# Placing the rounded operands of a split fp32 matmul: buffers at multiples of 256 bytes, token chunks unevenly spaced

**Trace summary.** One profiled execution on the slowest core, in us unless ns is written; L12 is line 12 of the kernel. 1 busy time (PEld: TensorE's weight loads), 2 busy tenths in 40 slices (PEclk: granted clock), 3 DMA queues, 4 the chain that ended last, 5 costly groups with the idle time before them and its releaser, 6 DMA issues.

```text
span 1544.1 us, 24155 instructions
## 1 busy us (share of the span) xinstructions
PE 1501.7 (97%) x8496; PEld 1300.1 (84%) x8496; DVE 1267.8 (82%) x1538; ACT 1106.0 (72%) x1399; POOL 42.8 (3%) x66
## 2 busy tenths in 40 slices
PE   8998999999899899999999999999999999999997
PEld 8888899998888878888888888888888888888786
DVE  5634766666865879999999999999999999999997
ACT  6435644444755758788788888788788788788786
POOL 1000000000001000000000000000000000000000
PEclk9998999999999999999999999999999999999999
DMA  9441655673534549999999999999999999999992
GB/s 367 140 144 55 191 191 192 218 285 112 221 133 150 200 191 356 389 398 381 369 391 381 369 383 383 375 384 374 376 383 371 371 385 376 377 382 371 397 372 99
DMA packets 57173, 462.54 MB, mean 300 GB/s; under 512 B 7321, under 2 KB 7569, under 8 KB 25105
## 3 DMA queue, kind: packets, MB, share of 16 engines
q1 hardware_dynamic: 49344, 425.38, 71.4%
q0 software_dynamic: 5840, 26.91, 5.5%
q10 hardware_dynamic: 1920, 9.35, 1.5%
HBM read 446.24 MB, written 16.98 MB: 300 GB/s over the span
## 4 chain that ended last, share of the span: by engine, by line
PE 87%; DVE 6%; ACT 3%; DMA 2%; issue 2%; SPq 0%; DVEq 0%; ACTq 0%; POOL 0%
PE bank L620 26%; PE bank L621 26%; PE bank L622 26%; DMA ring<-in_w_moe 2%; PE bank L1308 1%; DVE wlo L2684 1%; PE bank L778 1%; ACT whi L1423 1%; DVE wlo L2002 1%; PE bank L615 0%; DMA m<-in_m 0%; PE bank L1269 0%; PE bank L1278 0%; PE bank L775 0%; ACT X L1615 0%
## 5 line engine op out<-in xcount | busy, mean ns | idle before, releaser
L2684 DVE TENSOR_TENSOR wlo<-ring,whi 128x1024 fp32r<-128x1024 f32 x672 | 804.6, 1223 | 65.5 <-ACT whi L1899 29.6
L1899 ACT ACTIVATE whi<-ring 128x1024 fp32r<-128x1024 f32 x672 | 711.1, 1065 | 166.0 <-PE bank L622 157.6
L620 PE MATMUL bank<-whi,high 128*128 128x512 f32 x1344 | 531.7, 396 | 1.3 <-DVE low L2776 0.8
L622 PE MATMUL bank<-whi,low 128*128 128x512 f32 x1344 | 524.7, 390 | 0.0
L621 PE MATMUL bank<-wlo,high 128*128 128x512 f32 x1344 | 524.2, 390 | 0.0
L620 PEld LDWEIGHTS bank<-whi,high 128*128 128x128 f32 x1344 | 252.7, 188 | 54.1 <-DVE wlo L2684 3.0
L622 PEld LDWEIGHTS bank<-whi,low 128*128 128x128 f32 x1344 | 252.4, 188 | 53.4
L621 PEld LDWEIGHTS bank<-wlo,high 128*128 128x128 f32 x1344 | 252.9, 188 | 49.5
L620 PE MATMUL bank<-high,whi 128*128 128x264 f32 x928 | 271.9, 293 | 7.7 <-issue 3.5
L621 PE MATMUL bank<-low,whi 128*128 128x264 f32 x928 | 265.8, 286 | 0.0
L622 PE MATMUL bank<-high,wlo 128*128 128x264 f32 x928 | 265.5, 286 | 0.0
(11 more groups left out here) (413 smaller groups left out, 1064.7 us busy)
## 6 DMA issues: line engine op xcount, KB each, us to landing
ring<-in_w_moe SPq DMA_DIRECT2D x224, 1536.0 KB, 8.8
ring<-in_w_in SPq DMA_DIRECT2D x24, 1024.0 KB, 5.0
ring<-in_w SPq DMA_DIRECT2D x22, 1024.0 KB, 4.8
ring<-in_w SPq DMA_DIRECT2D x7, 1536.0 KB, 7.7
ring<-in_w_out SPq DMA_DIRECT2D x4, 1536.0 KB, 6.5
state<-in_state ACTq DMA_DIRECT2D x1, 4096.0 KB, 14.8
arena<-vrows POOLq DMA_DIRECT2D x8, 512.0 KB, 5.7
o_Cs<-state POOLq DMA_DIRECT2D x1, 4096.0 KB, 12.5
```

Of the source, the lines that this page charges most:

```text
L620: pe.matmul(out, xh, wh, start=start, stop=False)
L622: return pe.matmul(out, xl, wh, start=False, stop=stop)
L1899: A_(whi[:, g % NSPLIT, :], ring[:, s % RING, (g % 3) * D:(g % 3 + 1) * D], ACT.Copy).then_inc(whi_ready, 1)
L2684: V.tensor_tensor(wlo[:, g % NSPLIT, :], ring[:, s % RING, (g % 3) * D:(g % 3 + 1) * D], whi[:, g % NSPLIT, :].bitcast(F32), ALU.subtract) ...
```

**Timings so far.**

- time, median of 3 executions: 1544.96 us (1544.7 to 1547.72)
- the profiled execution, its span: 1544.1 us
- TensorE (PE) busy: 1501.7 us, 97%
- TensorE weight loads (PEld) busy: 1300.1 us, 84%
- VectorE (DVE) busy: 1267.8 us, 82%
- ScalarE (ACT) busy: 1106.0 us, 72%
- DMA, mean over the span: 300 GB/s
- granted TensorE clock, mean: 0.989 of full speed

**Task.**

```python
def _swiglu(x, w1, w3, w2):
    return (jax.nn.silu(x @ w1) * (x @ w3)) @ w2

# layer 0
z = x @ w_in_even                                  # 1024 -> 3600, then HGRN2 and GLA
x = _layernorm(ALPHA * x + y @ w_out_even)
x = _layernorm(ALPHA * x + _swiglu(x, w1_dense, w3_dense, w2_dense))   # width 2816
# layer 1
z = x @ w_in_odd                                   # 1024 -> 3080, then mLSTM
x = _layernorm(ALPHA * x + y @ w_out_odd)
# top 2 of 8 experts for each token, width 3584
y = 0
for e in range(N_EXPERTS):
    y = y + gate[..., e:e + 1] * _swiglu(x, w1[e], w3[e], w2[e])
x = _layernorm(ALPHA * x + y)
```

**Change tried.** It moves buffers and does nothing else: instructions, shapes and order are the same. A pad of 96 bytes before `whi` brings `whi`, `wlo`, `high` and `low` from 160 modulo 256 to 0 modulo 256. The eight token chunks in `high` and `low` had lain 1056 bytes apart, at 160, 192, 224, 0, 32, 64, 96 and 128 modulo 256; now gaps are left so that they lie at 0, 32, 96, 160, 0, 32, 96 and 160. `high` grows from 8448 to 8704 bytes and `low` to 8640. The gathered tokens of the experts (`xgh`, `xgl`, `hTh`, `hTl`) stay back to back, with tiles of 512 bytes, and move with the buffer from 160 to 0 modulo 256. `yh0` and `yl0` don't move; the small buffers and `X`, `R`, `SQ` behind `low` move up.

```diff
+LINE = 256
+CHUNK_STARTS = (0, 32, 96, 160)
+CHUNK_AT, _end = [], 0
+for _k in range(KD):
+    _end += next(_g for _g in range(0, LINE, 32) if (4 * _end + _g) % LINE in CHUNK_STARTS) // 4 if _k else 0
+    CHUNK_AT.append(_end)
+    _end += N
+CHUNKS_WIDE = _end
...
         con = sb("con", [P, NCON])
+        sb("pad", [P, (-filled[0] % LINE) // 4])
 
         whi, wlo = sb("whi", [P, NSPLIT, D], F32R), sb("wlo", [P, NSPLIT, D], F32R)
-        high, low = sb("high", [P, KD * N], F32R), sb("low", [P, KD * N], F32R)
-
-        Xh, Xl = (t[:, :].rearrange("p (k n) -> p k n", k=KD) for t in (high, low))
+        high, low = sb("high", [P, -(-4 * CHUNKS_WIDE // LINE) * LINE // 4], F32R), sb("low", [P, CHUNKS_WIDE], F32R)
+
+        Xh, Xl = ([t[:, at:at + N] for at in CHUNK_AT] for t in (high, low))
...
-                        mm = split_product(out, whi[:, g % NSPLIT, w], wlo[:, g % NSPLIT, w], hi[:, c, :], lo[:, c, :],
+                        mm = split_product(out, whi[:, g % NSPLIT, w], wlo[:, g % NSPLIT, w], hi[c], lo[c],
                                            n == 0, n == KD - 1)
...
-                V.tensor_tensor(lo[:, k, :], src[:, k, :], hi[:, k, :].bitcast(F32), ALU.subtract).then_inc(xl_ready, 1)
+                V.tensor_tensor(lo[k], src[:, k, :], hi[k].bitcast(F32), ALU.subtract).then_inc(xl_ready, 1)
```

More of the change, by code:

```diff
@@ L240, in hidden_parts @@
         def hidden_parts(f):
-            return (first_h[:, 0, f, :], first_h[:, 1, f, :]) if f < HAHEAD else (Xh[:, f % KD, :], Xl[:, f % KD, :])
+            return (first_h[:, 0, f, :], first_h[:, 1, f, :]) if f < HAHEAD else (Xh[f % KD], Xl[f % KD])
         yh0 = in_arena("yh0", [P, KD * N], F32R, YH_AT)
         yl0 = in_arena("yl0", [P, KD * N], F32R, ARENA - STATE + 6144)
-        Yh, Yl = (t[:, :].rearrange("p (k n) -> p k n", k=KD) for t in (yh0, yl0))
+        Yh, Yl = ([t[:, k * N:(k + 1) * N] for k in range(KD)] for t in (yh0, yl0))
         osh = gate0.rearrange("p j n -> p (j n)")[:, 0:2 * 512]
@@ L662, in projection_by_inputs @@
                     for g, out in zip(range(first, last), outs):
-                        pe.matmul(out, whi[:, g % NSPLIT, w], hi[:, c, :], start=(c == 0), stop=False)
-                        pe.matmul(out, wlo[:, g % NSPLIT, w], hi[:, c, :], start=False, stop=False)
+                        pe.matmul(out, whi[:, g % NSPLIT, w], hi[c], start=(c == 0), stop=False)
+                        pe.matmul(out, wlo[:, g % NSPLIT, w], hi[c], start=False, stop=False)
                     pe.wait_ge(xl_ready, KD * stage + c + 1)
                     for g, out in zip(range(first, last), outs):
-                        mm = pe.matmul(out, whi[:, g % NSPLIT, w], lo[:, c, :], start=False, stop=(c == KD - 1))
+                        mm = pe.matmul(out, whi[:, g % NSPLIT, w], lo[c], start=False, stop=(c == KD - 1))
                         if c == KD - 1:
@@ L677, in _ @@
                 w = slice(c * P, (c + 1) * P)
-                pe.matmul(out, whi[:, 0, w], Xh[:, c, :], start=(c == 0), stop=False)
-                pe.matmul(out, whi[:, 0, w], Xl[:, c, :], start=False, stop=False)
+                pe.matmul(out, whi[:, 0, w], Xh[c], start=(c == 0), stop=False)
+                pe.matmul(out, whi[:, 0, w], Xl[c], start=False, stop=False)
             pe.wait_ge(low_ready, 1)
             for c in range(KD):
-                mm = pe.matmul(out, wlo[:, 0, c * P:(c + 1) * P], Xh[:, c, :], start=False, stop=(c == KD - 1))
+                mm = pe.matmul(out, wlo[:, 0, c * P:(c + 1) * P], Xh[c], start=False, stop=(c == KD - 1))
             done(mm)
@@ L1212, in _ @@
             out = job("lgT")
-            spin(out[:, 0:N], 6, Xh[:, 0, 0:P], Xh[:, 1, :])
+            spin(out[:, 0:N], 6, Xh[0][:, 0:P], Xh[1])
             pe.wait_ge(var_ready, 3)
-            spin(out[:, 0:N], 5, Xh[:, 0, 0:P], Xh[:, 1, :])
+            spin(out[:, 0:N], 5, Xh[0][:, 0:P], Xh[1])
             pe.wait_ge(rstd_ready, 3)
-            spin(out[:, 0:N], 5, Xh[:, 0, 0:P], Xh[:, 1, :])
+            spin(out[:, 0:N], 5, Xh[0][:, 0:P], Xh[1])
             out = out[0:NE, 0:N]
@@ L1241, in _ @@
             out = job("rank")
-            spin(out[:, 0:N], 10, Xh[:, 0, 0:P], Xh[:, 1, :])
+            spin(out[:, 0:N], 10, Xh[0][:, 0:P], Xh[1])
             pe.wait_ge(route1, 1)
-            spin(out[:, 0:N], 6, Xh[:, 0, 0:P], Xh[:, 1, :])
+            spin(out[:, 0:N], 6, Xh[0][:, 0:P], Xh[1])
             pe.wait_ge(sel_ready, 1)
@@ L1385, in _ @@
             wait_bank(spare_bank)
-            spin(bank[spare_bank][:, 0:N], 10, Xh[:, 0, 0:P], Xh[:, 1, :])
+            spin(bank[spare_bank][:, 0:N], 10, Xh[0][:, 0:P], Xh[1])
             for b in range(8):
                 wait_bank(b)
-            spin(bank[spare_bank][:, 0:N], 6, Xh[:, 0, 0:P], Xh[:, 1, :])
+            spin(bank[spare_bank][:, 0:N], 6, Xh[0][:, 0:P], Xh[1])
             gather_first()
@@ L1408, in round_input @@
             def round_input(src, k, to=Xh):
-                A_(to[:, k, :], src[:, k, :], ACT.Copy).then_inc(xh_ready, 1)
+                A_(to[k], src[:, k, :], ACT.Copy).then_inc(xh_ready, 1)
             def round_tile(g):
@@ L1613, in gained @@
                 if n < 2:
-                    A_(Xh[:, k, :], R[:, k, :], ACT.Identity, scale=gain, bias=shift).then_inc(xh_ready, 1)
+                    A_(Xh[k], R[:, k, :], ACT.Identity, scale=gain, bias=shift).then_inc(xh_ready, 1)
                 A_(X[:, k, :], R[:, k, :], ACT.Identity, scale=gain, bias=shift).then_inc(x_ready, 1)
@@ L2283, in rest_of_x @@
                 dve.wait_ge(x_ready, KD * n + k + 1)
-                V.tensor_tensor(Xl[:, k, :], X[:, k, :], Xh[:, k, :].bitcast(F32), ALU.subtract).then_inc(xl_ready, 1)
+                V.tensor_tensor(Xl[k], X[:, k, :], Xh[k].bitcast(F32), ALU.subtract).then_inc(xl_ready, 1)
             def layernorm(n, g=None):
```

**Effect.** New time over old: 1.0022, so close to no change.

The kernel takes 1547.76 us (median of 12 executions, 1546.06 to 1549.74) against 1544.57 us before (12, 1541.23 to 1547.72): ratio 1.0022, 95% interval 1.0013 to 1.0030, so 2.0 to 4.6 us slower. The profiled execution took 1548.02 us, its span is 1546.2 us against 1544.1.

What follows compares the result with a forecast made beforehand. TensorE's matmul stream was taken to bound the kernel. Gains of 2.3 us ahead of the experts and 2 us in them were summed to 4 us, giving 1541 us, range 1528 to 1547 us.

Steps and rivals of the forecast that it cites:

- What bounds the kernel: Wherever the change acts: TensorE streams matmuls with next to no idle time, so only the distance between their starts matters.
- evening that out: Ahead of the experts: one chunk of eight costs about 0.02 us a tile more; removing that over 116 tiles gives 2.3 us.
- an average over a likely nothing and a small chance of much: In the experts: 2 us counted for placement, with at most 30 us kept if placement caused the matmuls' excess over 0.2133 us.
- The rival it named: Experts' operands slower at 0 than 160 by 1 ns a matmul, 4 us, nothing gained before: 1549 us; slower overall 0.09.

**Why the prediction was wrong: the cost of a place is not the chunk's own.**

The forecast was 1541 us, 4 us faster, with a range up to 1547; measured was 1547.76 us against 1544.57, 2.0 to 4.6 us slower.

**What bounds the kernel: right in the main.** The prediction said that TensorE streams matmuls with almost no idle time and that only the distance of their starts counts. A stretch of 3798 matmuls of the experts and one of 984 of the dense feed-forward, bracketed by the same matmuls in both traces, took 830.25 us instead of 829.50 and 119.66 instead of 119.38, at a granted clock of 1.00 in both; no new wait was needed for this loss. When, by another placement, only TensorE's matmuls in the experts became 7 ns slower, the kernel took 24 us more while VectorE and ScalarE kept their 1223 and 1065 ns. Ahead of the experts, where TensorE also waits between stages, the time follows the streams less closely: chunks at 160, 0, 32 and 96, spaced otherwise than by the change, made a tile 46 ns dearer, 5.3 us over 116 tiles, and the kernel 1.1 to 4.3 us slower.

**The main cause of the measured loss** is that both halves of the change make the streams a little slower, each where the other does nothing:

- The gaps between the token chunks made a tile ahead of the experts (24 matmuls, three for each of the eight chunks) take 2911.5 instead of 2902.5 ns; 116 tiles times 9 ns is an estimate of 1.0 us. With the gaps alone a tile took 2910.6 ns and the kernel 0.15% longer (0.05 to 0.26%), with the experts' stretch at 829.57 us, as before.
- Moving all four buffers from 160 to 0 modulo 256 made an expert's matmul take 227.66 instead of 227.38 ns; 4032 times 0.28 ns is 1.1 us. With that move alone a matmul took 227.65 ns, and the dense stretch 119.37 us, as before; the ratio of the times, 1.0009 (0.9998 to 1.0020), is by itself not clear of nothing, but the experts' stretch took 829.48 to 829.57 us in each of three kernels with the buffers at 160 and 830.25 to 830.31 in each of three with them at 0.

Together that is 2.1 us, at the low end of the measured 2.0 to 4.6. About 1 us of the median difference of 3.2 us is not located in the traces: waits and clock drops outside the streams differ by 1 to 3 us from one profile to the next. The mean granted clock is a candidate. Over the executions on record one thousandth less of it goes with about 1 us more, and the kernel before ran from 1540.03 us at 0.994 to 1548.52 at 0.988. The change's executions had 0.9892 on average and 33 of the kernel before 0.9904; an estimate from this, at equal clock, leaves about 2.2 us (1.3 to 3.0) between them, and 1.1 us (0.5 to 1.7) for the common move alone. Whether the change itself lowers the clock is not shown. Why a common move of all four buffers reaches the experts at all is open; it changes their place only against the weights' ring, the other working buffers and the small ones, and none of that was tried.

**The step that failed ahead of the experts** was "evening that out": one chunk of eight was taken to cost 0.02 us a tile more, the other seven the same at seven offsets, and the change to remove it, for 2.3 us. In place of the gain of 20 ns a tile came a loss of 9. Two errors lie in the step. Read from some tens of starts to a hundredth of a microsecond, the pattern was too coarse: over all tiles four chunks were dear (363 to 370 ns for their three matmuls) and four cheap (358 to 361), and the cheap ones were at 0, 32, 96 and 160, the offsets that the change keeps. And the cost was taken to belong to the chunk's offset, which it does not. With all four buffers moved by 96 bytes and the chunks back to back, each chunk lay at another offset and the pattern stayed. With the chunks at 160, 0, 32 and 96 and the buffers at 160 as before, but other gaps between the chunks, the tile took 2948.6 ns. With 96 bytes between weights and tokens the pattern turned by three chunks, and with 96 bytes between high and low the tile rose to 2934.5 ns. In these runs a chunk's cost depends on where the weights and its neighbours in the sequence lie, so four places that were cheap in one sequence were not cheap in another. By what rule is open.

**The step that failed in the experts** was the 2 us counted as "an average over a likely nothing and a small chance of much". The sign was wrong, 1.1 us lost in place of 2 gained, and the size had no row behind it. The prediction was right that no row tied a gain in the experts to placement, and no layout tried came below the 227.38 ns of the kernel before. The rival it named, experts' operands slower at 0 than at 160 by 1 ns a matmul, had the right sign and place at 3.6 times the measured 0.28 ns; that its 1549 us lies near the measured time is in part luck, because the gaps, which it counted as nothing, cost about 1 us as well and another is not located.

**How much placement can cost** neither the forecast nor the theories tested after it had. 96 bytes put between the weights' buffers and the tokens' made the kernel 1.6% slower (1569.55 against 1545.57 us), 6.84 ns for each of the experts' matmuls; 96 bytes between high and low alone made it 1.3% slower. The change moved all four together and widened high by 256 bytes, so that in the experts all four stayed where they had been modulo 256 against each other. That fits its small effect there; that it is the reason is argued from these two other placements, not shown beyond them.

The Trainium skill (SBUF — State Buffer, on SBUF's 16-byte cachelines, under "Door 1: The DMA port swizzle") says that an access pays when it crosses to another 16-byte line. By that rule alone none of these layouts would differ, since every buffer and chunk here starts at a multiple of 32 bytes; the runs differ by up to 1.6%, so something that the rule does not name acts on TensorE's reads here. The same page of the Trainium skill ("SBUF: two separate sides") says that on the engines' side TensorE never waits on anyone. The runs are in keeping with that, though they do not prove it: with the tokens moved by 96 bytes the others' durations and the clock stayed, and only TensorE slowed. What exactly it waited for no run shows.

**What to carry to other kernels.**

Where TensorE streams without a wait, treat the places of all its operands in a partition as one setting, measured as a whole: here moving the tokens' buffers, or one of them, by 96 bytes against the others cost 1.6% and 1.3%, and moving all four together at most 0.2%. Costs read off one layout do not carry over to another offset by offset. To see a change of a fraction of a nanosecond, bracket a long uninterrupted stretch by the same two matmuls in both traces; it resolved 0.3 us, where a dozen executions left the time uncertain by 1.7 us either way.

**What the runs showed of the hardware.**

- The rate of fp32 matmuls (in the rounded form, fp32r) that follow each other without a wait depends on where their operands lie in the partition against each other, with durations of the other engines and the clock unchanged: 227.38 to 234.22 ns for 512 columns, 121 to 123 ns (2902.5 to 2950.0 ns for 24) for 264 columns. A shift of one buffer by 96 bytes also slowed matmuls that do not read it.
- The effect is exact enough to be a fingerprint: two kernels whose buffers differ by a common 96 bytes gave 119.38 and 119.37 us for the same 984 matmuls, the two with the change's gaps 119.66 and 119.64 us, and the two with the other gaps 121.73 and 121.71 us.
- In all eight kernels the experts' matmuls of 512 columns took 227.38 ns or more at a granted clock of 1.00.
